# Score steps of a top-k search dealt in twos between the gate matmuls

### Which function is being tuned?

```python
def block(args):
    qb, qib, wb, start = args
    qpos = start + jnp.arange(Q_BLOCK)
    causal = key_pos[None, :] <= qpos[:, None]
    rel = jax.nn.relu(jnp.einsum('bqhd,bsd->bqhs', qib.astype(f32), k_idx32))
    iscore = jnp.einsum('bqhs,bqh->bqs', rel, wb.astype(f32)) * idx_scale
    iscore = jnp.where(causal[None], iscore, NEG_INF)
    _, sel = lax.top_k(iscore, top_k)
    ...
```

### What does the change do?

Two places in the generators are changed. In `search_steps` the number of score steps that are out by the end of a bisection round is rounded down to an even one. In `weave` a score step with an even `q` is emitted together with the step behind it in the side list; any other step is emitted alone, as before. The steps, their operations and the buffers stay the same; only their order in the list differs.

```diff
@@ search_steps
             for i in pr:
                 if i >= 2:
                     yield ("BI", i, it)
-            want = (it + 1) * len(nxt) // ITERS
+            want = (it + 1) * len(nxt) // ITERS // 2 * 2
             yield from nxt[done:want]
             done = want
@@ weave
         yield s
         gone += t
         while done < len(side) and spent < gone * rate:
-            spent += side_us(side[done])
-            yield side[done]
-            done += 1
+            both = 2 if side[done][0] == "S" and side[done][3] % 2 == 0 else 1
+            for x in side[done:done + both]:
+                spent += side_us(x)
+                yield x
+            done += both
     yield from side[done:]
```

### What does the profiler show before the change?

One profiled execution on the slowest core, in us unless ns is written; L12 is line 12 of the kernel. 1 busy time (PEld: TensorE's weight loads), 2 busy tenths in 40 slices (PEclk: granted clock), 3 DMA queues, 4 the chain that ended last, 5 costly groups with the idle time before them and its releaser, 6 DMA issues.

```text
span 3173.6 us, 42990 instructions; the slowest of 8 cores (3151.2 to 3173.6 us)
## 1 busy us (share of the span) xinstructions
PE 2928.3 (92%) x16592; PEld 1328.7 (42%) x16592; DVE 1701.2 (54%) x2663; ACT 1371.8 (43%) x1938; POOL 594.9 (19%) x798
## 2 busy tenths in 40 slices
PE   7999799988899988999899999889997999989996
PEld 2444333444334433444444445434443445534442
DVE  2115889348789977946475315631155315664115
ACT  2111256445466665657675217531111217752114
POOL 0011133110111242201001102430111101251014
PEclk9999899999999999999999999999998999999998
DMA  7457644557433324554565535354499545656442
GB/s 138 80 99 167 148 71 90 110 132 179 84 63 73 68 44 80 111 117 89 114 160 114 115 70 135 76 87 78 98 186 222 81 75 132 138 144 123 78 70 71
DMA packets 166938, 342.16 MB, mean 108 GB/s; under 512 B 55632, under 2 KB 76112, under 8 KB 166608
## 3 DMA queue, kind: packets, MB, share of 16 engines
q0 software_dynamic: 55456, 190.41, 36.3%
q1 hardware_dynamic: 111280, 149.01, 15.8%
HBM read 468.36 MB, written 60.33 MB: 167 GB/s over the span
## 4 chain that ended last, share of the span: by engine, by line
PE 69%; DVE 14%; ACT 6%; DMA 5%; issue 4%; POOL 1%; SPq 1%; DVEq 0%; POOLq 0%; ACTq 0%
PE pp L1246 68%; DVE hn L1674 3%; DVE mk L1679 2%; DVE t L1671 2%; DVE I L1674 2%; DMA qk_s<-stg 1%; SPq L2023 1%; DVE act L1671 1%; DVE stg L1769 1%; ACT eX L1516 1%; DMA vb_s<-vbs 1%; ACT eO L1516 1%; ACT sq L1516 1%; ACT rdo L1516 1%; POOL h L1971 1%
## 5 line engine op out<-in xcount | busy, mean ns | idle before, releaser
L1246 PE MATMUL pp<-hn,w 128*128 128x512 bf16 x7232 | 1647.1, 384 | 75.1 <-DVE hn L1674 39.3
L1246 PEld LDWEIGHTS pp<-hn,w 128*128 128x128 bf16 x7232 | 698.9, 99 | 962.0 <-DVE hn L1674 87.1
L1246 PE MATMUL pp<-act,w 128*128 128x512 bf16 x2816 | 668.1, 382 | 11.5 <-DVE act L1671 7.9
L1671 DVE TENSOR_TENSOR act<-sg,pp 128x512 bf16<-128x512 f32 x352 | 240.5, 685 | 655.0 <-PE pp L1246 637.6
L1516 ACT ACTIVATE sg<-pp 128x512 f32<-128x512 f32 x416 | 246.4, 595 | 732.1 <-PE pp L1246 727.0
L1246 PEld LDWEIGHTS pp<-act,w 128*128 128x128 bf16 x2816 | 250.2, 98 | 329.3 <-issue 64.1
L1516 ACT ACTIVATE eX<-pp 128x1024 bf16<-128x1024 f32 (+1 forms) x296 | 281.7, 977 | 152.1 <-PE pp L1246 150.8
L1516 ACT ACTIVATE sq<-h 128x1024 bf16<-128x1024 f32 x144 | 151.3, 1054 | 453.1 <-DVE h L1674 232.0
L1674 DVE SCALAR_TENSOR_TENSOR hn<-h,gsb,rstd 128x512 bf16<-128x512 f32 x256 | 212.7, 894 | 62.9 <-ACT rstd L1516 62.9
L1965 POOL TENSOR_TENSOR sq<-sq,sq 128x1024 bf16<-128x1024 bf16 x68 | 151.1, 2222 | 285.0 <-ACT sq L1516 284.8
L1674 DVE SCALAR_TENSOR_TENSOR I<-rb,WI,I 128x512 f32<-128x512 f32 (+3 forms) x280 | 191.8, 685 | 23.8 <-ACT rb L1516 16.4
(11 more groups left out here) (114 smaller groups left out, 2186.7 us busy)
## 6 DMA issues: line engine op xcount, KB each, us to landing
w<-ffn_a_wg POOLq DMA_DIRECT2D x44, 512.0 KB, 7.2
w<-ffn_a_wu POOLq DMA_DIRECT2D x44, 512.0 KB, 8.3
w<-ffn_b_wg POOLq DMA_DIRECT2D x44, 512.0 KB, 6.0
w<-ffn_b_wu POOLq DMA_DIRECT2D x44, 512.0 KB, 8.0
w<-ffn_a_wd POOLq DMA_DIRECT2D x32, 512.0 KB, 7.1
hs<-h SPq DMA_DIRECT2D x32, 512.0 KB, 5.4
h<-hs SPq DMA_DIRECT2D x32, 512.0 KB, 9.4
w<-ffn_b_wd POOLq DMA_DIRECT2D x32, 512.0 KB, 6.8
```

The lines of the kernel that those rows point to most:

```text
L1246: return pe.op(eng.matmul(out, lhsT=lhsT, rhs=rhs, start=start, stop=stop))
L1671: return dve.op(eng.tensor_tensor(out=out, in0=a, in1=b, op=op))
```

### How fast was the old version?

| | |
|---|---|
| time, median of 3 | 3176.34 us (3166.33 to 3591.89) |
| profiled execution, its time | 3175.14 us |
| its span on the slowest core | 3173.6 us |
| spans of the 8 cores | 3151.2 to 3173.6 us |
| granted TensorE clock, mean of each core | 0.971 to 0.976 |
| TensorE matmul busy | 2928.3 us (92%) |
| VectorE busy | 1701.2 us (54%) |
| ScalarE busy | 1371.8 us (43%) |
| GpSimd busy | 594.9 us (19%) |
| score matmuls on the slowest core | 320, from 372.0 to 1279.1 us |

### Did it help?

Change in run time: +0.23%.

The change made the kernel slightly slower. The median is 3182.93 us against 3174.14 us before, over 20 executions of each. The ratio is 1.0023, with a 95% interval of 1.0013 to 1.0033, which is 4 to 10 us, about 7 us in the middle (0.0023 x 3174). The medians take in 6 slower executions of the kernel before (3323.74 us and more) and 8 of the changed one (3426.89 us and more); the ratio leaves them out.

A forecast was written before the change was run, and what follows sets the result against it. The prediction took TensorE to set the pace, with VectorE close behind. From 3176 us it took off 5 us for fewer switches and added 1 us for lumps on VectorE, giving 3172 us, range 3158 to 3188 us.

The forecast's parts named there:

- TensorE paces the second search: Where the search is woven into gate steps, TensorE sets the pace: busy 98.7 of 100 us, VectorE close behind at 94.6.
- The saving by fewer switches: Between gate and score matmuls, 23 to 40 new pairs save TensorE 5 to 8 us; 5 us was taken.
- the price of 0.21 us a pair: At gates, two single score steps cost 0.43 us each, two together 0.65 us; each new pair gives back about 0.21 us.
- The cost of lumps on VectorE: A pair's doubled accumulations run ahead of the gate's product, which frees the gate's PSUM bank; put at 1 us.
- most lumps fit in the slack of the four-bank ring: At the gates, the ring of four PSUM banks was thought to absorb most doubled accumulations, leaving 1 us of cost.
- waits for gate products doubling from 11.4 us: If lumps double TensorE's 11.4 us of second-search waits in both searches, the gain is eaten: about 3188 us.

### Why the prediction missed

The forecast was 4 us faster; the change is about 7 us slower (4 to 10 us). The main cause is the pairs dealt between the steps of the first output projection. There a pair of score steps, the residual add on VectorE behind it, the norm's square on ScalarE and the next pair's relu form a ring, and the stretch took 51.8 us against 46.7 us (means of the 8 cores). Three changes to the order show it:

- With pairs there and nowhere else, the stretch took 52.8 us.
- With single steps put back there alone, it took 46.2 us, and the kernel came from a ratio of 1.0027 (1.0013 to 1.0041) to one of 1.0008 (0.9998 to 1.0018) to the kernel before, on the same chip. The two intervals overlap; the second searches of the two traces, 552.9 and 548.4 us, agree with the difference.
- With all pairs kept and only each square put one projection step later, it took 47.8 us.

VectorE stood idle for the relu in this stretch for 5.3 us or more on every core in the three traces with the ring, and for 0.0 us in all the others.

The steps of the prediction in turn:

- That TensorE paces the second search: right in the gates, where it was busy 98.7 of 100 us. In the output projection it was wrong to carry this over. VectorE was all but full there before the change (0.68 us for a residual and 1.5 us for a score step, in a period of 2.15 us), so any idle time of VectorE lengthens the stretch.
- The saving by fewer switches, put at 5 us for both searches (5 to 8 us worked out): it is real, and the price of 0.21 us a pair was right in the second search. Entries into score matmuls fell there from 82 to 54, and the search's time without waits and without what the lower clock cost fell by 6.3 us (7.4 us if the lower clock is counted inside waits too), 0.22 us for each entry saved. In the first search, by the same measure, 15 entries fewer gave back only 0.7 us. Together it is 7.0 us.
- The cost of lumps on VectorE, put at 1 us as "most lumps fit in the slack of the four-bank ring": this is the step that failed. In the second search alone the waits of TensorE rose by 7.7 us. The place was missed too. In the gates, which the argument was about, the waits did not rise (6.2 us before, 6.0 us after). They rose in the output projection (8.3 to 13.0 us), where a square on ScalarE hangs on a residual behind the lump, and in the down projection (4.8 to 9.2 us), by a wait of 3.8 us for a square and a longer one for the last gate product. The argument looked at the engine that frees the bank and not at the order of the third engine.
- The lower clock was in no term of the forecast. The time at 1.2 GHz rose by 14.0 us, and by 11.7 us outside the waits, worth 5.9 us. 7.6 us of the 14.0 lie in the output and down projections, where TensorE stood still more; 6.4 us lie in stretches whose waits did not rise, and their cause is open.
- The way in which the time could end slower, waits for gate products doubling from 11.4 us to give 3188 us: the direction was right and the mechanism was not. Those waits reached 14.8 us on the slowest core. Their rise sits largely at the handover to the down projection, where the wait for the last gate product went from 1.8 to 3.9 us.
- The even number of score steps in a bisection round, the other half of the change, was not priced. Alone it measured a ratio of 1.0007 (0.9996 to 1.0019), and 547.2 us for the second search against 546.5 us. It makes ScalarE wait for GpSimd 40.7 us and not 28.0 us, off the path.

What stays open: how the loss in the down projection splits. With singles dealt there too, the wait of 3.8 us for the square vanished, but the stretch still took 98.1 us against 96.0 us before, and the wait of 4.0 us for the last gate product at the handover was not taken away by any run that kept pairs between the gates. Whether all pairs would pay with the output and the down projection both mended was not tried in one kernel, and the time of the kernel with the squares later is only known within a wide interval (ratio 1.0007 to 1.0085).

### What carries over to other kernels?

When side work is dealt between steps of several kinds, price a lump for each kind: here the same pair fitted between all but the last of the gates of 3.45 us and stalled between projection steps of 1.8 us, where VectorE had nothing to spare. Before grouping, follow the loop through all in-order engines: the item that the lump delays, who reads it, and what stands behind that reader. An instruction that waits for the lump and stands ahead of the lump's own next input (here the square ahead of the relu) turns a pipeline into a ring; moving it behind that input undid the ring with every pair kept. And give the clock a term of its own: here 7.7 us more of waits came with 5.9 us more lost to the lower clock.

### What did the runs show of the hardware?

In a program this busy, time at the lower clock can cost nearly as much as the waits. Over the second search, 7.7 us more of idle time came with 14.0 us more at 1.2 GHz, and in the second trace of the same kernel 6.6 us came with 16.1 us. Only 7.6 of the 14.0 us lie in stretches whose waits rose, so the waits are not shown to be its only cause. In the gates alone a single stretch at the lower clock near 895 us was the difference between cores at 176.8 us and cores at 178.2 us in the same execution of the kernel before, with the same instructions.

Going from 128-row matmuls to 64-row score matmuls and back has a price of its own: 28 entries fewer gave back 6.3 us, 0.22 us each.
